# Moving one more modulation part of layer 1 onto VectorE, in layer 0's down-projection

## The edit

Part 9 joins `SUMMED`. VectorE now does 16 tiles (parts 8 and 9) in layer 0's down-projection, two for each output tile `t`: part 8 in t = 0 to 3, part 9 in t = 4 to 7. Part 8's rows are added up and turned inside the down-projection, behind tiles 4 and 5. In layer 1, part 9's rows are added up between scan and attention (`sum_rows` with `close=False`), and TensorE's products of part 10 (`ada_second`) go on in the same PSUM bank, in 8 tiles where there were 16 for the pair. Layer 0's own pair (3, 4) stays as it was.

```diff
--- before.py
+++ after.py
@@ -77,7 +77,8 @@
     return tiles
 
 
-SUMMED = (5, 6, 7, 8, 11)
+SUMMED = (5, 6, 7, 8, 9, 11)
+ADA_DOWN = [[(8 + t // 4, t % 4 * 2 + a) for a in range(2)] for t in range(8)]
 
 
 def last_tile(L, p):
@@ -89,7 +90,8 @@
     turns = []
     for layer in range(DEPTH):
         first = 6 * layer
-        turns += [(first + 2,), (first + 3, first + 4)] + [(p,) for p in range(first + 5, min(first + 8, 6 * DEPTH))]
+        pair = [(first + 3, first + 4)] if layer == 0 else [(first + 3,), (first + 4,)]
+        turns += [(first + 2,)] + pair + [(p,) for p in range(first + 5, min(first + 8, 6 * DEPTH))]
     return [(p, k) for turn in turns for k in range(KD) for p in turn]
 
 
@@ -470,7 +472,10 @@
                 for i in range(2):
                     load_w(L, N_WIN + i, wout_d[L * N_WOUT + i])
                 for k in range(KD):
-                    load_ada(L * 6 + 3, k, 2)
+                    if L:
+                        load_ada(L * 6 + 4, k)
+                    else:
+                        load_ada(L * 6 + 3, k, 2)
                 sp.wait_ge(ret_state, L * 4 + 2)
                 sp.dma_start(sret_d[L], rout[:]).then_inc(stored, 16)
                 sp.wait_ge(ck_ready, L * 3 + 3)
@@ -501,7 +506,8 @@
                     for j in range(2):
                         load_w(L, DOWN + j, wf2_d[L * N_F2 + i * 2 + j], F2BLK, i, 2)
                     if L + 1 < DEPTH:
-                        load_ada(8, i)
+                        for p, k in ADA_DOWN[i]:
+                            load_ada(p, k)
             for k in range(0, KD, 2):
                 sp.wait_ge(y_ready, k + 2)
                 sp.dma_start(y_d[:, k:k + 2, :], sq[:, k:k + 2, :]).then_inc(stored, 16)
@@ -555,14 +561,22 @@
                     last = tp(ps[:, bank, i * P:(i + 1) * P], adac[:, i * P:(i + 1) * P], ident)
                 last.then_inc(ada_tr, 1)
 
-            def sum_rows(p, turn):
+            def ada_second(k):
+
+                pe.wait_ge(ada_in[k % 4], 10 * 32 + 16 * (k // 4) - 48)
+                for j in range(4):
+                    last = mm(ps[j * CW:(j + 1) * CW, 4, 256:512], cond[:, k, :],
+                              adas[:, k % 4, j * 256:(j + 1) * 256], start=False, stop=(k == KD - 1))
+                last.then_inc(ada_used, 1)
+
+            def sum_rows(p, turn, close=True):
 
                 pe.wait_ge(ada_used, p * KD + KD + 4)
                 pe.wait_ge(ada_out, turn)
                 for s in range(2):
                     for j in range(4):
                         last = mm(ps[j * CW:(j + 1) * CW, 4, 0:256], pick[:, s, :], acc[:, s, j * 256:(j + 1) * 256],
-                                  start=(s == 0), stop=(s == 1))
+                                  start=(s == 0), stop=(close and s == 1))
                 last.then_inc(acc_ps, 1)
 
             def sum_squares(summed, total, squared, newest):
@@ -685,9 +699,7 @@
                         win_tile(L, 1, k, TB)
                         if k == 3:
                             turn_dt(L)
-                if L:
-                    sum_rows(L * 6 + 2, L * TURNS + 1)
-                else:
+                if L == 0:
                     for k in range(4):
                         ada_block(L * 6 + 2, k)
                 win_block(L, 2)
@@ -738,7 +750,8 @@
 
 
                 pe.wait_ge(tr_ready, L * 4 + 3)
-                ada_turn(L * TURNS + 1, bank=7)
+                if L == 0:
+                    ada_turn(L * TURNS + 1, bank=7)
                 pe.wait_ge(tr_ready, L * 4 + 4)
                 for s, (c, d) in enumerate(STATE_JOBS):
                     pe.wait_ge(vte_ready, L * 4 + s + 1)
@@ -866,8 +879,13 @@
                 query(1)
                 ret_states((2, 3))
                 pe.wait_ge(ssd_y, L * 3 + 3)
-                ada_block(L * 6 + 3, 0, 2)
-                ada_block(L * 6 + 3, 1, 2)
+                if L:
+                    sum_rows(L * 6 + 3, L * TURNS + 2, close=False)
+                    ada_second(0)
+                    ada_second(1)
+                else:
+                    ada_block(L * 6 + 3, 0, 2)
+                    ada_block(L * 6 + 3, 1, 2)
                 pe.wait_ge(u_ready, L * N_WIN + N_WIN)
                 ret_scores(0)
                 rrow = slice(KR0, KR0 + ROPE)
@@ -875,13 +893,18 @@
                    start=True, stop=True).then_inc(krot_ps, 1)
                 query(2)
                 query(3)
-                ada_block(L * 6 + 3, 2, 2)
+                if L == 0:
+                    ada_block(L * 6 + 3, 2, 2)
                 pe.wait_ge(gsq_ready, L * 4 + 3)
                 pe.wait_ge(kr_ready, L * 3 + 3)
                 for m in range(4):
                     last = mm(ps[m * CW:(m + 1) * CW, 7, 0:T], ones[:, 0:CW], sq_c[:, m, :], start=True, stop=True)
                 last.then_inc(parts_ps, 1)
-                ada_block(L * 6 + 3, 3, 2)
+                if L:
+                    ada_second(2)
+                    ada_second(3)
+                else:
+                    ada_block(L * 6 + 3, 3, 2)
                 pe.wait_ge(ret_state, L * 4 + 4)
                 pe.wait_ge(q_taken, L * HM + HM)
                 for h in range(HM):
@@ -892,10 +915,15 @@
                 ret_scores(1)
                 pe.wait_ge(parts_taken, L + 1)
                 mm(ps[:, 7, 0:T], ones, sq_c[:, 0, :], start=True, stop=True).then_inc(ms_ready, 1)
-                ada_block(L * 6 + 3, 4, 2)
+                if L == 0:
+                    ada_block(L * 6 + 3, 4, 2)
                 ret_values(1)
                 ret_scores(2)
-                ada_block(L * 6 + 3, 5, 2)
+                if L:
+                    ada_second(4)
+                    ada_second(5)
+                else:
+                    ada_block(L * 6 + 3, 5, 2)
                 ret_values(2)
 
                 pe.wait_ge(ck_ready, L * 3 + 3)
@@ -903,7 +931,8 @@
                 for hp in range(2):
                     c0 = C_UKV + hp * 128
                     mm(ps[:, 2 + hp, 0:512], small[:, c0:c0 + 128], ck[:, 0:512], start=True, stop=True).then_inc(k_ps, 1)
-                ada_block(L * 6 + 3, 6, 2)
+                if L == 0:
+                    ada_block(L * 6 + 3, 6, 2)
                 pe.wait_ge(ry_taken, L + 1)
                 for m in range(2):
                     last = mm(ps[:, m, 0:T], cc(K_BD), ry[:, m, :], start=True, stop=True)
@@ -917,7 +946,11 @@
                         pe.wait_ge(vm_ready, L * 4 + kt - 1)
                     mm(ps[:, 2 if kt % 2 else 7, 0:256], ck[:, kt * P:kt * P + P], wv, start=True, stop=True)\
                         .then_inc(vm_ps, 1)
-                ada_block(L * 6 + 3, 7, 2)
+                if L:
+                    ada_second(6)
+                    ada_second(7)
+                else:
+                    ada_block(L * 6 + 3, 7, 2)
                 pe.wait_ge(q_ready, L * 2 + 2)
                 pe.wait_ge(centred, L + 1)
                 pe.wait_ge(gsq_ready, L * 4 + 4)
@@ -1070,9 +1103,20 @@
                 pe.wait_ge(hid_lo_ready, L * KF + KH2)
                 ffn_down(0, 0, True)
                 ffn_down(0, 1)
-                with pe.Fori(1, KD // 2) as i:
-                    ffn_down(i, 0)
-                    ffn_down(i, 1)
+                if L + 1 < DEPTH:
+                    with pe.Fori(1, 2) as i:
+                        ffn_down(i, 0)
+                        ffn_down(i, 1)
+                    ffn_down(2, 0)
+                    sum_rows(8, TURNS + 1)
+                    ffn_down(2, 1)
+                    turn_beside(TURNS + 1)
+                    ffn_down(3, 0)
+                    ffn_down(3, 1)
+                else:
+                    with pe.Fori(1, KD // 2) as i:
+                        ffn_down(i, 0)
+                        ffn_down(i, 1)
             sum_squares(DEPTH * 12, ny[:, 1, :], DEPTH * 16, nv[:, 1, :])
 
 
@@ -1660,9 +1704,7 @@
                     tt(tedt[:, d], tedt[:, d], dts[:, 0:48].rearrange("p (c d h) -> p d c h", c=NCH, d=2)[:, d],
                        ALU.mult).then_inc(tedt_ready, 1)
                 split_lo(L, 5)
-                if L:
-                    summed_rows(L * 6 + 2)
-                else:
+                if L == 0:
                     ada_rows(L * 6 + 2)
                 h8 = "p (h n) -> p h n"
                 dve.wait_ge(h0_copied, L + 1)
@@ -1670,7 +1712,8 @@
                     tt(enter[1 - d][half].rearrange(h8, h=HS), small[half, C_H0S:C_H0S + 512].rearrange(h8, h=HS),
                        cd[half].unsqueeze(2).to_broadcast([64, HS, 64]), ALU.mult).then_inc(hs_decayed, 1)
 
-                ada_mod(L * TURNS + 1, L * 6 + 2, bank=7)
+                if L == 0:
+                    ada_mod(L * TURNS + 1, L * 6 + 2, bank=7)
                 dve.wait_ge(st_ps, L * 4 + 2)
                 nc.vector.tensor_copy(sout[:].rearrange("p d n -> p (d n)"), ps[:, 6, :]).then_inc(ssd_state, 1)
                 dve.wait_ge(st_ps, L * 4 + 4)
@@ -1957,8 +2000,13 @@
```

(9 more changed lines are left out.)

## The computation

```python
def _modulation(cond, w_ada, b_ada):
    m = jax.nn.silu(cond) @ w_ada + b_ada
    return jnp.split(m[:, None, :], 6, axis=-1)

def _layer(x, cond, lp, ctx, rope):
    sh1, sc1, g1, sh2, sc2, g2 = _modulation(cond, lp['w_ada'], lp['b_ada'])
    h = _rmsnorm(x, lp['norm1_w']) * (1 + sc1) + sh1
    u = h @ lp['w_in']
    ...
    mix = jnp.concatenate([y_ssd.astype(x.dtype), y_ret.astype(x.dtype), y_mla.astype(x.dtype)], axis=-1)
    x = x + g1 * (mix @ lp['w_out'])
    h2 = _rmsnorm(x, lp['norm2_w']) * (1 + sc2) + sh2
    a, gt = jnp.split(h2 @ lp['ffn_w1'], 2, axis=-1)
    x = x + g2 * ((jax.nn.silu(a) * gt) @ lp['ffn_w2'])
```

## Where the time went without the edit

| | |
|---|---|
| time, median of 3 | 1026.23 us (1026.20 to 1026.52) |
| profiled execution, own time | 1025.52 us |
| its span in the profile | 1023.6 us |
| PE busy | 992.7 us (97%) |
| DVE busy | 729.3 us (71%) |
| ACT busy | 449.3 us (44%) |
| mean granted TensorE clock | 0.996 |

### Profiler output for the unedited kernel

The page is one execution under the profiler, slowest core; times in us unless marked ns, Lnnn a source line. Parts: engine busy times, 40 slices in busy tenths (PEclk is TensorE's granted clock), DMA queues, the critical chain, the costliest instruction groups (busy, mean ns, idle before and its releaser), DMA issues.

```text
span 1023.6 us, 15786 instructions
## 1 busy us (share of the span) xinstructions
PE 992.7 (97%) x6264; PEld 913.7 (89%) x6264; DVE 729.3 (71%) x1243; ACT 449.3 (44%) x730; POOL 102.0 (10%) x99
## 2 busy tenths in 40 slices
PE   8999999999999999999999999999999999999995
PEld 4798894789999999999999889567999999999995
DVE  5697878878888879657678887896888555553333
ACT  3466556455333333343335665544643333333321
POOL 0003333003000000000001332300200000000100
PEclk9999999999999999999999999999999999999998
DMA  9842246225554555354442234541544333323331
GB/s 383 353 182 97 89 160 233 106 84 219 187 207 162 201 203 187 107 186 169 159 166 84 72 123 166 172 166 42 206 165 164 124 124 123 123 85 119 136 113 62
DMA packets 30681, 158.79 MB, mean 155 GB/s; under 512 B 3424, under 2 KB 4384, under 8 KB 20128
## 3 DMA queue, kind: packets, MB, share of 16 engines
q1 hardware_dynamic: 28896, 145.96, 39.4%
q10 hardware_dynamic: 1728, 12.06, 2.8%
HBM read 155.48 MB, written 2.52 MB: 154 GB/s over the span
## 4 chain that ended last, share of the span: by engine, by line
PE 86%; DVE 6%; ACT 3%; DMA 3%; issue 1%; POOL 0%; SPq 0%; DVEq 0%; POOLq 0%; ACTq 0%
PE ps L518 25%; PE ps L520 25%; PE ps L519 25%; DMA adas<-wada_dram 3%; DVE wlo L1412 1%; PE ps L547 1%; PE ps L605 1%; ACT whi L1088 1%; PE ps L981 1%; PE ps L960 1%; PE ps L779 1%; PE ps L859 1%; PE ps L969 0%; PE ps L564 0%; PE ps L806 0%
## 5 line engine op out<-in xcount | busy, mean ns | idle before, releaser
L518 PE MATMUL ps<-h_hi,whi 128*128 128x386 f32 (+1 forms) x1104 | 379.3, 344 | 3.2 <-DVE wlo L1412 2.1
L520 PE MATMUL ps<-h_hi,wlo 128*128 128x386 f32 (+1 forms) x1104 | 374.8, 339 | 0.0
L519 PE MATMUL ps<-h_lo,whi 128*128 128x386 f32 (+1 forms) x1104 | 373.3, 338 | 0.0
L1412 DVE TENSOR_TENSOR wlo<-stage,whi 128x2048 fp32r<-128x2048 f32 (+2 forms) x106 | 219.5, 2071 | 104.0 <-ACT whi L1088 103.0
L1088 ACT ACTIVATE whi<-stage 128x2048 fp32r<-128x2048 f32 (+2 forms) x106 | 184.3, 1738 | 210.4 <-PE ps L520 210.1
L518 PEld LDWEIGHTS ps<-h_hi,whi 128*128 128x128 f32 x1104 | 208.5, 189 | 10.3 <-issue 8.6
L519 PEld LDWEIGHTS ps<-h_lo,whi 128*128 128x128 f32 x1104 | 208.7, 189 | 0.3
L520 PEld LDWEIGHTS ps<-h_hi,wlo 128*128 128x128 f32 x1104 | 207.5, 188 | 0.0
L518 PE MATMUL ps<-hid_hi,whi 128*128 128x384 f32 x352 | 118.4, 336 | 0.0
L520 PE MATMUL ps<-hid_hi,wlo 128*128 128x384 f32 x352 | 118.3, 336 | 0.0
L519 PE MATMUL ps<-hid_lo,whi 128*128 128x384 f32 x352 | 118.3, 336 | 0.0
(11 more groups left out here) (304 smaller groups left out, 1157.0 us busy)
## 6 DMA issues: line engine op xcount, KB each, us to landing
stage<-wf_dram SPq DMA_DIRECT2D x44, 1024.0 KB, 4.8
adas<-wada_dram SPq DMA_DIRECT2D x80, 512.0 KB, 5.8
stage<-wf_dram SPq DMA_DIRECT2D x32, 704.0 KB, 4.1
stage<-win_dram SPq DMA_DIRECT2D x18, 1024.0 KB, 4.8
stage<-wout_dram SPq DMA_DIRECT2D x8, 1024.0 KB, 6.0
adaf<-wada_dram ACTq DMA_DIRECT2D x6, 1024.0 KB, 15.3
small<-small_dram SPq DMA_DIRECT2D x2, 1202.5 KB, 10.5
stage<-win_dram ACTq DMA_DIRECT2D x2, 1024.0 KB, 13.5
```

What stands on the lines that cost most here:

```text
L518: mm(out, ah, bh, start=(k == 0), stop=False)
L519: mm(out, ah, bl, start=False, stop=False)
L520: return mm(out, al, bh, start=False, stop=(k == n - 1))
L1412: tt(wlo[:, g % 2, 0:width], stage[:, g % 2, 0:width], whi[:, g % 2, 0:width].bitcast(F32), ALU.subtract)\
```

## Measured

New time over old: 1.0039, so close to no change.

The changed kernel took 1030.65 us (1029.56 to 1031.37, six runs) against 1026.18 us before, a ratio of 1.0039 with a 95% interval of 1.0026 to 1.0052: 4.5 us slower, where 2.8 us had been forecast.

A forecast was written before the change was run, and what follows sets the result against it. In layer 0's down-projection TensorE never waits and VectorE must hand it split weight blocks in time. The terms summed as 1026.2 + 5.2 - 1.6 - 0.8 = 1029.0 us, range 1023.8 to 1031.5 us.

The forecast's parts named there:

- The stalls: Layer 0's down-projection: TensorE waits for late weight splits at every second tile and at layer 1's first block; 5.2 us lost.
- The last stall, ahead of layer 1: Where layer 1's first, wider weight block follows the down-projection: about 1.0 us lost, within the 5.2 us.
- The moved row sum and turn of part 8: Layer 1, ahead of the state products: the first part's turn, which waited for a copy, leaves; 0.8 us gained.
- The stretch before attention: Layer 1: eight of sixteen weight tiles leave TensorE; 1.6 us gained, though transfer waits were 7.02 and 6.38 us.
- The forecast's 0.7 us at the masking: Layer 1 before attention, where VectorE waited 0.74 us before the masking at 661.92: 0.7 us gained, part of 1.6 us.
- the 0.9 us behind it: Layer 1, behind that masking and before attention: 0.9 us gained, the rest of the 1.6 us.
- The rival forecast: Stalls shrink to about 2 us, transfers pace attention's start, giving back 6 of 13.4 us: 1022.2 us; chance of faster 0.20.

## Looking back

### Why the prediction came true, and where its terms were off

**The main cause.** In layer 0's down-projection VectorE does four multiply-adds per tile instead of two, in front of the next weight split (the low half of a weight block, without which TensorE can't go on). The split had 1.20 us of slack and came 2.68 us later, so TensorE stood still ahead of tiles 3, 5 and 7 and ahead of layer 1: 6.06 us. With two additions of zeros put into the kernel before, and nothing else, it took 1031.87 us against 1025.96 us; with all of the change's work kept and the additions of five of the sixteen weight tiles moved between a tile's two splits, 1025.27 us. The time was a matter of VectorE's order, not of transfers: in that last kernel TensorE was busy for 93.35 of 93.43 us of the stretch at 204 GB/s.

**The stalls, forecast at 5.2 us.** The mechanism and its rhythm were right: every second tile, and layer 1's start. Behind a stall VectorE does its two splits back to back and is in time for the next tile. The size was short by 0.9 us. The forecast had 1.35 us for each of two stalls, which is two more multiply-adds of 1.28 us against a slack of 1.20 us; the first was 1.73 us. Three things were left out. The second pair starts 0.21 us after the first has ended, so that the split comes 2.68 us later and not 2.55 us. In that gap VectorE's queue waits for both additions of the first tile and signals its weight buffer free (`dve.sem_inc(ada_used, 1)`, L1487, at 463.10 us); where zeros were added and one multiply-add waits only for the completion of the one before, the gap is 0.04 us (461.78 to 461.82 us). TensorE's product starts 0.16 us after the split has ended (467.52 to 467.68 us). And the slack had been measured up to ScalarE's start on the next block, while TensorE's next product was due 0.20 us ahead of that (465.95 and 466.15 us). These are 0.49 us; 0.11 us comes off, since the pair began that much earlier, counted back from ScalarE's start (6.32 us after 6.21 us). The last stall, ahead of layer 1, was forecast at 1.0 us and was 0.99 us.

**The moved row sum and turn of part 8: one term too large, one left at nothing.** Both leave layer 1 and come into the down-projection. The forecast counted 0.8 us gained in layer 1 for the turn, and no cost in the down-projection. This step missed on both sides. In layer 1 the way to the scan was shorter by 0.36 us only, though TensorE was busy for 1.14 us less (55.95 us after 57.09 us). In the down-projection the turn cost 0.2 us and another 0.5 us is spread over single steps; the row sum was hidden in a stall, in which TensorE stood still anyway. Why the gain was small is shown by the chain of the changed kernel (start, us, what):

```profile
581.22 1.82 ACT whi L1132
583.06 2.29 DVE wlo L1456
585.35 1.44 DVE late L1712
586.83 0.69 DVE small L1712
587.55 0.70 DVE sout L1718
588.29 0.62 PE ps L792 x8
```

VectorE and ScalarE pace this stretch: the split, the decay of the entering states and the copy of the state products follow each other without a hole, and the row products wait for them. In the kernel before, TensorE waited 1.2 us for a copy of 0.42 us on VectorE, between the split and the decay of 1.20 us. Without the copy that wait is gone, but the decay takes 1.53 us in the timeline (1.44 us in the chain), and TensorE waits 0.7, 0.6 and 0.5 us for ScalarE and VectorE instead. A GpSimd operation runs beside the decay in both kernels, for 0.66 us of it before and 0.98 us after; that this lengthens it is not shown. With the stalls removed by the order alone the gain is the same: the way to the scan took 58.19 us after 58.56 us.

**The stretch before attention, forecast at 1.6 us of 13.4 us of waits.** The mechanism was right and the size near: 1.30 us in the changed kernel. With part 9 given back to TensorE, and the additions of part 8 spread, the stretch was 1.55 us longer than with the additions spread alone (31.54 us against 29.99 us). In the kernel before, the chain had two waits of 7.02 and 6.38 us for transfers, but other work ran within them, and TensorE stood still for transfers for 1.6 us in all (it was busy for 29.32 of 31.31 us). VectorE's own chain was close behind. It waited for TensorE's score products twice, ahead of its maskings; in the changed kernel both waits are gone (timeline; first two lines before, last two after):

```profile
661.92 0.69 DVE L1779 TENSOR_TENSOR ew<-ps,upad 128x512 f32<-128x512 f32 x1 [0.74 <-PE ps L833]
665.44 0.69 DVE L1779 TENSOR_TENSOR ew<-ps,upad 128x512 f32<-128x512 f32 x1 [0.63 <-PE ps L833]
...
668.46 0.69 DVE L1822 TENSOR_TENSOR ew<-ps,upad 128x512 f32<-128x512 f32 x1
671.38 0.69 DVE L1822 TENSOR_TENSOR ew<-ps,upad 128x512 f32<-128x512 f32 x1
```

Counted from the first query product (645.73 and 652.98 us), the first masking begins 0.71 us sooner and the second 1.31 us sooner, and 1.30 us is what the stretch gained. The forecast's 0.7 us at the masking was right; the 0.9 us behind it was 0.6 us. Leaving out part 9 took 3.15 us of products and 1.6 us of waits from TensorE, but nothing more could be gained: from the weight split at 666.13 us on, VectorE runs without a hole of 0.1 us until the last step ahead of the squares. TensorE waits instead (timeline of the changed kernel, with the idle time and what ended it):

```profile
664.12 0.85 PE L901 MATMUL ps<-sq_c,const 128*32 128x384 f32 x8 [1.26 <-DVE kr L1847]
...
669.20 0.44 PE L858 MATMUL ps<-ew,xt 128*64 128x128 f32 x4 [0.73 <-DVE ew L1822]
...
677.55 2.30 PE L947 MATMUL ps<-small,ck 128*128 128x256 f32 x8 [0.67 <-DVE nv L1509]
...
681.62 0.56 PE L958 MATMUL ps<-xt,const 128*128 128x384 f32 x1 [0.77 <-ACT xt L1367]
```

These waits are for the rotated key, the masked scores, the reciprocal root and the squares. At the averaging product (675.32 us; 670.77 us before) the changed kernel was 2.7 us ahead of its place before, counted from the first query product; 1.4 us of that was lost again by 681.62 us.

**The rival forecast, stalls of about 2 us and 6 us back before attention (1022.2 us),** did not come about, in either half. The second half could be ruled out from the kernel before: its 1.99 us of idle time and the 3.15 us of products that leave make 5.1 us, if nothing else took their place. The first half could be had by more than that: with the stalls removed by the order alone, the kernel came level with the one before (0.9997, 0.9988 to 1.0007), not faster. The stretches gained 0.4 and 1.3 us, and the down-projection lost 1.6 us, 1.4 us of it for the row sum and the turn, which TensorE does in the open in a stretch that it bounds.

**The sum.** By the stretches the change cost 5.15 us, where 2.8 us had been forecast. All terms missed the same way: the down-projection by 1.61 us (6.81 after 5.2), the way to the scan by 0.44 us (0.36 after 0.8), the stretch before attention by 0.30 us (1.30 after 1.6). The time stayed inside the stated 1023.8 to 1031.5 us since that range was wide.

**What stays open.** The medians of the changed kernel and the one before differ by 4.5 us, the stretches by 5.15 us; the difference is within what single executions scatter (1029.56 to 1031.37 us). What made TensorE late for VectorE before attention, the transfers or its products of part 9, was not separated.

### What to carry to other kernels

Before giving work to an engine that is 60 to 70% busy, find the one hand-over per round that the bottleneck waits for, and set its slack against the addition: here 1.20 us against 2.68 us, while with all of the new work the engine still had 17.5 us of idle time in the stretch (93.43 - 75.92 us, stalls removed). That idle time lay in front of another instruction, and moving a part of the new work there took all of the stalls away. Work taken off the bottleneck engine pays only until the next engine is the limit; look for that engine's own waits for the bottleneck (here 0.74 + 0.63 us of VectorE's, where 1.3 us was gained): 1.14 us less of TensorE's time before the scan was worth 0.36 us, and 3.15 us less before attention, with two waits of 13.4 us in the chain, was worth 1.3 us. The chain's wait for a transfer is not the time that TensorE stood still: here 13.4 us against 1.6 us.

### What the runs showed of the hardware

In the down-projection the first multiply-add behind most residuals takes 2.04 us where the others take 1.28 us, in the kernel before and after. A GpSimd addition starts 0.2 us ahead of each of these. Timeline of GpSimd in the changed kernel:

```profile
459.62 1.16 POOL L2080 TENSOR_TENSOR ny<-nv 128x384 f32<-128x384 f32 x1 [215.75 <-ACT nv L1422]
```

The multiply-add begun at 459.83 us is 0.76 us longer than its neighbours, of the 0.95 us that the GpSimd operation still had to run. The Trainium skill says in "SBUF — State Buffer", section "SBUF: two separate sides", that a VectorE operation with two SBUF inputs and a GpSimd operation that reads SBUF exclude each other, and that the one which started first keeps the shared ports for its whole instruction. The trace agrees, nearly in size: 0.76 us of lengthening. Where the GpSimd operation started 0.36 us ahead (509.26 and 509.62 us) and had 0.81 us to run, the multiply-add took 1.89 us, 0.61 us longer; and the last pair in the kernel before (525.76 us), with no GpSimd operation beside it, has no long one (1.28 us for its first). No run here took the GpSimd operation away.

For a float32 addition of two tensors of N columns the Trainium skill has the formula (N + 151) / 0.96 ns ("VectorE: DVE Perf Modes", section "The TRN2 errata — SBUF-src ops pay a fixed extra latency per instruction"), which gives an estimate of 1624 ns for 1408 columns. The splits of that width are subtractions with a rounded result, and they took 1.62 to 1.63 us in every kernel here.
